# Forming the modulation of a layer in pieces: 16 tiles in the first stage, 32 beside the first mixer's heads, and the context's 16 of 48 in the second MLP

**Profile.** How to read it: one execution, slowest core, us unless ns; L and a number is a source line. 1 busy time by engine, 2 the same in 40 slices (tenths; PEclk the granted TensorE clock), 3 DMA queues, 4 the chain that set the end, 5 groups by cost and what they waited for, 6 DMA issues and landing times. The chain is left out here.

```text
span 4455.9 us, 52480 instructions
## 1 busy us (share of the span) xinstructions
PE 3667.2 (82%) x17647; PEld 3039.5 (68%) x17647; DVE 2714.8 (61%) x5515; ACT 1487.4 (33%) x2569; POOL 463.4 (10%) x456
## 2 busy tenths in 40 slices
PE   0688899699958889968887978954466999999999
PEld 0566777588746677757665836743356999999998
DVE  6566524377556552437775565469995666667676
ACT  1344434232234443422222343321233333333332
POOL 0000000101000000011001200221001222222222
PEclk9899999899989999989988988976798999999999
DMA  7211122245121112224431200020158777777775
GB/s 297 76 50 39 43 71 85 95 179 198 66 77 47 42 43 67 84 89 172 155 123 59 70 5 5 29 70 17 49 142 289 268 278 290 263 272 284 264 285 206
DMA packets 259644, 583.87 MB, mean 131 GB/s; under 512 B 116080, under 2 KB 135280, under 8 KB 256880
## 3 DMA queue, kind: packets, MB, share of 16 engines
q1 hardware_dynamic: 208320, 395.09, 25.3%
q0 software_dynamic: 51120, 186.14, 12.0%
HBM read 551.55 MB, written 29.62 MB: 130 GB/s over the span
## 5 line engine op out<-in xcount | busy, mean ns | idle before, releaser
L313 PE MATMUL ps<-mix_w,mix_h 128*128 128x384 f32 (+1 forms) x2304 | 535.4, 382 | 93.8 <-DVE mix_w L726 74.2
L2819 PE MATMUL ps<-peer_h,peer_u 128*128 128x384 f32 x3072 | 559.8, 337 | 37.8 <-DVE peer_u L2917 28.8
L2819 PEld LDWEIGHTS ps<-peer_h,peer_u 128*128 128x128 f32 x3072 | 542.6, 189 | 48.0 <-DVE peer_u L2917 29.0
L313 PEld LDWEIGHTS ps<-mix_w,mix_h 128*128 128x128 f32 x2304 | 422.5, 195 | 197.7 <-DVE mix_w L726 82.0
L2830 PE MATMUL ps<-peer_v,peer_coef 128*128 128x512 f32 x2304 | 547.8, 391 | 0.0
L2830 PEld LDWEIGHTS ps<-peer_v,peer_coef 128*128 128x128 f32 x2304 | 430.6, 188 | 85.3
L1084 PE MATMUL ps<-mix_h,mlp_u 128*128 128x512 f32 x1536 | 367.7, 401 | 122.9 <-DVEq L1180 122.8
L1084 PEld LDWEIGHTS ps<-mix_h,mlp_u 128*128 128x128 f32 x1536 | 298.3, 195 | 191.2 <-DVEq L1180 127.9
L1095 PE MATMUL ps<-mlp_coef,mlp_v 128*128 128x512 f32 x1536 | 354.3, 392 | 19.5 <-DVEq L1191 19.5
L726 DVE TENSOR_TENSOR mix_w<-mix_raw,mix_w 128x1024 fp32r<-128x1024 f32 (+1 forms) x164 | 185.4, 1145 | 278.5 <-ACT mix_w L526 277.6
L1095 PEld LDWEIGHTS ps<-mlp_coef,mlp_v 128*128 128x128 f32 x1536 | 290.5, 189 | 81.0 <-DVEq L1191 20.3
(11 more groups left out here) (506 smaller groups left out, 5948.1 us busy)
## 6 DMA issues: line engine op xcount, KB each, us to landing
peer_raw_u<-in_u_tiles SPq DMA_DIRECT2D x128, 512.0 KB
peer_raw_v<-in_v_tiles SPq DMA_DIRECT2D x128, 512.0 KB, 14.8
mlp_tiles<-in_w_ada POOLq DMA_DIRECT2D x96, 512.0 KB, 4.4
mix_raw<-in_w_rest SPq DMA_DIRECT2D x68, 512.0 KB, 3.6
mlp_raw_u<-in_w_up SPq DMA_DIRECT2D x64, 512.0 KB, 9.2
mlp_raw_v<-in_w_down SPq DMA_DIRECT2D x16, 2048.0 KB, 8.1
set_ring<-in_w_ada SPq DMA_DIRECT2D x48, 512.0 KB, 8.6
mix_raw<-in_w_a SPq DMA_DIRECT2D x48, 512.0 KB, 4.0
```

What stands on the lines that cost most here:

```text
L313: last = pe.matmul(proj(u, n_cols), M.H[:, x, k, b * P:(b + 1) * P], V.w[:, y, i % SLOTS_W, k % 2 * n_cols:(k % 2 + 1) * n_cols], start=k ...
L2819: last = pe.matmul(bank(M.ps, 6 + t % 2, DENSE), Q.u[:, x, t % 4, k * P:(k + 1) * P], Q.h[:, y, k, 0:DENSE], start=k + n == 0, stop=k == K ...
```

**Timings so far.**

| what | value |
|---|---|
| median of three runs | 4464.96 us |
| the profiled execution, own time | 4457.59 us |
| its span | 4455.9 us |
| PE busy | 3667.2 us (82%) |
| DVE busy | 2714.8 us (61%) |
| ACT busy | 1487.4 us (33%) |
| first stage, 0 to 85 us: DVE busy, traffic | 64.11 us, 349 GB/s |
| first mixer, 160 to 210 us: DVE busy | 30.68 us |
| second MLP, 2050 to 2350 us: PE waits for low parts (L1180) | 54.2 us |

**Task.**

```python
def first_block(x, c, ...):
    cond = jax.nn.silu(c)
    for l in range(DEPTH):                                  # 2 layers
        mod = (cond @ ada_w[l] + ada_b[l])[:, None, :]
        shift_m, scale_m, gate_m, shift_f, scale_f, gate_f = jnp.split(mod, 6, axis=-1)
        h = rms_norm(x, norm_mix_g[l]) * (1.0 + scale_m) + shift_m
        ...                                                 # attention of 8 + 12 heads
        x = x + gate_m * y
        h = rms_norm(x, norm_mlp_g[l]) * (1.0 + scale_f) + shift_f
        x = x + gate_f * (jnp.square(jax.nn.relu(h @ w_mlp_up[l])) @ w_mlp_down[l])
    return x

def second_block(x, c, ctx, c_ctx, w_ada, b_ada, ...):
    s_c, s_cc = jax.nn.silu(c), jax.nn.silu(c_ctx)
    for l in range(DEPTH_2):                                # 1 layer, so last is True
        mod_lat = (s_c @ w_ada[l] + b_ada[l])[:, None, :]
        mod_ctx = s_cc @ w_ada[l] + b_ada[l]
        sh1, sc1, gt1, sh2, sc2, gt2 = jnp.split(mod_lat, N_MOD, axis=-1)
        csh1, csc1, cgt1, csh2, csc2, cgt2 = jnp.split(mod_ctx, N_MOD, axis=-1)
        h_lat = rmsnorm(x, g_norm1[l]) * (1.0 + sc1) + sh1
        h_ctx = rmsnorm(ctx, g_norm1[l]) * (1.0 + csc1) + csh1
        ...
        if not last:
            ...                                             # the only use of cgt1, csh2, csc2, cgt2
```

**Modification.** In the first stage only the first 16 tiles (`SOON`) of the first layer's modulation are summed. The other 32 are loaded through the GpSimd queue into two buffers during the first mixer and summed there by the vector engine, one in each odd half up to 23 and one in each half from 24 to 43. In the second layer's MLP the vector loop is cut in two: the first two passes (16 tiles) sum with both rows, the other four with the latent row alone. The biases are added to what has been formed by then.

```diff
+SOON = 2 * KB
...
                                                               ("bv", 12, (TB, 3 * P))))
+    V.late_row, V.late = at("mix_late_row", 88 * K, D), at("mix_late", 92 * K, 2, D)
     V.mask = at("mix_mask", 118 * K, TB, W_B, dt=BF16)
...
         def _(pool):
+            if late_sums:
+                pool.dma_start(V.late_row[:, :], M.cond_rows[0]).then_inc(M.late_here[2], 16)
+            for n in range(late_sums):
+                if n >= 2:
+                    pool.wait_ge(late_used, n - 1)
+                pool.dma_start(V.late[:, n % 2], d["w_ada"][SOON + n]).then_inc(M.late_here[n % 2], 16)
             for i in LATE:
...
+            def late_sum(n):
...
+                if n == 0:
+                    dve.wait_ge(M.late_here[2], 16)
+                dve.wait_ge(M.late_here[n % 2], 16 * (n // 2 + 1))
+                dve.tensor_tensor_reduce(V.late[:, n % 2], V.late[:, n % 2], V.late_row[:, :], 1.0, 0.0, ALU.mult,
+                                         ALU.add, accum_out=M.mod[:, SOON + n, 0:1]).then_inc(late_used, 1)
+                if n == late_sums - 1:
+                    dve.wait_ge(late_used, late_sums)
+                    at, wide = COLS["ada_b"]
+                    step(dve.tensor_tensor(M.mod[:, SOON:wide, 0], M.mod[:, SOON:wide, 0], M.cols[:, at + SOON:at + wide],
+                                           ALU.add))
...
                 low(i)
+            done = 0
             for j in range(HALVES + 1):
+                if done < late_sums and (j % 2 == 1 or j >= A_FIRST):
+                    late_sum(done)
+                    done += 1
                 odd = j % 2
...
     SLOTS = E.slots
+    BOTH = 2
     with stage(nc, *[f"u_here{j}" for j in range(G)],
...
-        def side_sums(dve, step, g, m):
+        def side_sums(dve, step, g, m, conds):
...
             tile = side_tile(j)
-            for c, cond in enumerate(side.conds):
+            for c, cond in enumerate(conds):
                 to = tile
-                if c + 1 < len(side.conds):
+                if c + 1 < len(conds):
                     to = side.product[:, :]
...
             if m == KB - 1:
-                for c in range(len(side.conds)):
+                for c in range(len(conds)):
                     step(dve.tensor_copy(side.out[:, bass.ds(g * KB, KB), c], side.sums[:, c, :]))
...
-            def adds(g, summing=False):
+            def adds(g, conds=()):
                 for m in range(KB):
...
                     dve.sem_inc(added, 1)
-                    if summing:
-                        side_sums(dve, step, g, m)
+                    if conds:
+                        side_sums(dve, step, g, m, conds)
...
             step.again()
-            with dve.Fori(0, GROUPS - 2) as g:
+            with dve.Fori(0, BOTH) as g:
                 low_coef(g)
                 scales(g + 1, True, g)
-                adds(g, True)
+                adds(g, side.conds)
+                step.again()
+            with dve.Fori(BOTH, GROUPS - 2) as g:
+                low_coef(g)
+                scales(g + 1, True, g)
+                adds(g, side.conds[:1])
                 step.again()
...
     SLOTS = 8
-    SUMS = 48
+    SUMS = SOON
     ring, rows, opened = at("set_ring", 0, SLOTS, D), at("set_rows", 32, 3, D), at("set_open", 44, 3, D)
...
             step(dve.tensor_copy(M.gate_bias[:, :], col("gate_bias")))
-            step(dve.tensor_tensor(M.mod[:, :, 0], M.mod[:, :, 0], col("ada_b"), ALU.add))
+            n = 6 * KB if layer else SOON
+            step(dve.tensor_tensor(M.mod[:, 0:n, 0], M.mod[:, 0:n, 0], col("ada_b")[:, 0:n], ALU.add))
             step(dve.tensor_tensor(M.subln[:, :], col("subln"), col("lam_init")[:, 1:2], ALU.mult))
...
             dve.wait_ge(first_here, 16)
-            for c in range(2):
-                step(dve.tensor_tensor(M.mod[:, :, c], M.mod[:, :, c], cols("ada_b"), ALU.add))
+            for c, n in ((0, 6 * KB), (1, 2 * KB)):
+                step(dve.tensor_tensor(M.mod[:, 0:n, c], M.mod[:, 0:n, c], cols("ada_b")[:, 0:n], ALU.add))
             step(dve.scalar_tensor_tensor(M.gs[:, :], mod(1, 0), 1.0, cols("g1"), ALU.add, ALU.mult))
...
                        for layer in range(2)]
+        M.late_here = [ctx.enter_context(nc.semaphore(f"late_here{j}")) for j in range(3)]
         M.rows_here = [ctx.enter_context(nc.semaphore(f"rows_here{j}")) for j in range(4)]
```

More of the change, by code:

```diff
@@ L223, in mix_stage @@
               "ob_low", "mask_here", "opened", "oa_high", "oa_low", "mixed", "y_high", "y_ready", "sq_made", "sq_added",
-              "act_done", "dve_done"])
+              "late_used", "act_done", "dve_done"])
     with stage(nc, *names) as (block, *sems):
@@ L230, in mix_stage @@
          ob_low, mask_here, opened, oa_high, oa_low, mixed, y_high, y_ready, sq_made, sq_added,
-         act_done, dve_done) = sems[RAWS:]
+         late_used, act_done, dve_done) = sems[RAWS:]
+        late_sums = 6 * KB - SOON if layer == 0 else 0
         freed = (freed_even, freed_odd)
```

**Outcome.** Faster: a run takes 1.4% less time than it did.

| | before | after |
|---|---|---|
| median | 4465.28 us (4 runs) | 4403.87 us (4 runs, 4400.06 to 4405.19) |
| ratio after / before | | 0.9863, 95% interval 0.9846 to 0.988 |
| span of the profiled execution | 4455.9 us | 4398.6 us |
| PE busy | 3667.2 us | 3671.6 us |
| DVE busy | 2714.8 us | 2672.3 us |

A forecast was written before the change was run, and what follows sets the result against it. It took vector sums or transfers to bound the first stage, the vector engine's chain the attention, and waits for low parts the second MLP: 42 + 50 - 12 = 80 us saved, 4465 to 4385 us, range 4362 to 4410.

The forecast's parts named there:

- The first stage: First stage: 32 sums fewer save 41 us of vector time or 48 us of transfers; 42 us taken.
- The second MLP: Second layer's MLP: four of six looped groups drop the second sum, 55.8 to 43.3 us each; 50 us saved.
- The first 12 sums in the mixer: First layer's mixer, halves with only projections: vector engine about half idle, so these sums should cost nothing.
- The 20 sums in the attention: First mixer's attention, one sum in each half: most fits, 0.6 us of each 1.28 lands; 12 us lost.
- The strongest way to the other side: Several dependent waits stretch each of 20 attention halves (92 us), second MLP gains nothing: about 4515 us; chance of slower 0.02.

**Why the prediction was right in its direction and range, and too high in its gain.**

**The first stage: the time right, the limit wrong.** It was argued that 48 sums run back to back on the vector engine at 1.28 us each, and that 32 fewer give 41 us by that engine or 48 by the transfers, taken as 42. The next stage began 41.5 us earlier (54.93 us for 96.45). But 1.28 us was not the engine's time: where tiles were at hand the sums started 1.15 us apart (54.55 and 55.70 us), which for 32 is 37 us, and from 58 us on they started at the pace at which tiles landed, 1.28 us for 524288 bytes, or 410 GB/s. The 48 us came from 349 GB/s, a mean over 85 us that holds slower parts of the stage. At 410 GB/s the 16.8 MB are 41 us. The number hit because the spacing that was read as the engine's was the transfers'.

**The second MLP: right in its mechanism, a term mis-sized.** The argument was that the second sum of each tile makes TensorE wait for low parts, and that four passes with one sum run like the first layer's; 50 us was given. With the context's sums left out of four passes, and nothing else changed, the second MLP took 378.0 us for 420.9, 43 us less. The count of 344 matmuls in a window of 100 us was turned into 55.8 us a pass. But the window held two of the stops that come once a pass, where 100 us are 1.83 passes; from one matmul to its partner a pass later it was 54.5 to 54.8 us before and 43.5 to 43.6 after, 11.1 a pass, and four of them are 44 us. Of the 11.1, 9.06 are the wait and 2.05 are the matmuls behind it, slower by that much. A window that isn't a whole number of passes long gives a wrong rate.

**The first 12 sums in the mixer: the step failed.** They "should cost nothing", since the vector engine is half idle in the projections. From the mixer's first projection to the attention's first scores 6.3 us were lost. With the tiles loaded there but not summed the same stretch lost 3.1 us, with sums but no tiles 2.6, and with both but the sum at the end of a half's work it lost nothing (82.5 us for 82.8); kernels without sums or loads differ there by 1.0. The engine's average room was there; the head of the half was the wrong place. That the sum stood there ahead of low parts that TensorE was about to need is the likely reason, read from the program's order.

**The 20 sums in the attention: the chain was right, the share that fits was not.** The argument was that most of each sum fits into the vector engine's idle time, while some of it delays a peak in program order; 0.6 us of each 1.28 was to land, 12 us. The stretch lost 19.1 us, 0.95 a sum, with ScalarE waiting 15.3 us more for peaks and TensorE 9.8 more for the copies behind them. With the sums and no tile loaded there it lost 18.1; with the tiles loaded and no sum 1.4; with 8 sums instead of 20 it lost 10.7. So it is the vector engine's time, nearly all of it, though the engine was busy only 79.87 of these 124 us before. The place in the program isn't what costs here: with the sum moved from the head to the end of a half the stretch lost 20.9. Stretches without sums differ among themselves by up to 2.7 us, so the size is good to about that. By the Trainium skill ("PSUM — Partial Sum Buffer", Engine vs sequencer instructions) the vector engine's queue is strictly first in, first out; the trace agrees, with a peak that started at 263.20 us, behind a sum, though its scores had been finished by 257.70.

**What was left out: the clock.** A third to a half of the attention's loss isn't idle time. The same 533 matmuls were busy 116.54 us for 107.75, at a granted clock of 0.90 for 0.97, and eight value matmuls that took 1.16 us behind an idle time of 2.77 took 2.08 behind one of 4.24. The forecast priced only the wait. The Trainium skill ("TensorE: Matmul & The Clock Gate", HAM oscillation — how this bites in real kernels) says of a kernel that waits for its loads between bursts of matmuls that each wait puts TensorE back to its half rate. Here the waits are for the vector engine's chain, and the trace agrees, 2.08 us being twice the 1.05 us that this group takes in other steps, as 1.2 GHz is to 2.4.

**The main cause of the outcome.** 4403.87 us for 4465.28: 41.6 us from the 32 tiles that the first stage no longer loads and sums, 43 to 44 us from the context's sums that are not formed, less 24 us (19 to 23 by the mixer's stretches alone) that the 32 sums cost again in the first mixer, 19 of them in the attention. The strongest way to the other side, several dependent waits in each half (92 us) and nothing won in the MLP, didn't come: a sum cost at most about its own length. Two terms erred, both by promising too much: 12 us in the mixer and 6 in the MLP. They did not cancel; the gain was forecast at 80 us and measured at 61.4, and the time, 19 us above the forecast, fell inside the range because the range reached 25 us up.

**What to carry to other kernels.**

Work moved off a serial start into a pipelined stage is not priced by the engine's average idle share: take away the transfers and the work in turn, and price each stretch by the starts of the same matmuls. In a loop whose chain runs through the helping engine, count added work at its full length, with something for TensorE's clock; this case has it for one such loop. Where a helper engine works beside TensorE, compare one step of it with one TensorE tile: 3.74 against 2.72 us stalls every pass, and with one sum fewer the step has idle time left in its 2.72 us. And before an even spacing of instructions is taken for their length, compare it with a stretch where their inputs are at hand, here 1.28 against 1.15 us.

**What the runs showed of the hardware that was not expected.**

- Idle time came with slower matmuls. In the attention stretch 10.2 us more idle time came with 8.8 us more busy time for the same matmuls (granted clock 0.90 for 0.97); with the sums alone it was 11.8 us idle and 6.3 us busy (0.93).
- The part of the tiles that was loaded through the GpSimd queue in the attention stretch, about 9 MB (121 GB/s for 46 before, over 126 us, by an estimate from the windows), cost it at most 1.4 us, which is no more than the scatter of a stretch without sums (124.1 to 126.8 us).
- A stream of tiles of 524288 bytes into the first stage landed one every 1.28 us, 410 GB/s, at a DMA share of 1.03, and that was slower than the vector engine could sum them (1.15 us from start to start).
- The second block up to matmul 17600, with the same code but for one bias, took 2034.1 to 2040.6 us in eight profiles, so 3 us of lead gained or lost there can't be laid to the change.
